# The front of a Fourier and pooling encoder layer: squares, loads and projections in a new order

## The chip, the cores and the metric

One Trainium2 chip, all 8 cores. Each core works on its own share of the tokens and nothing is exchanged between them. The metric is the device time in microseconds of the slowest core. Before: 438.87 us, median of 3 runs (438.52 to 439.13).

## The reference

One encoder layer for two sequences of 2048 and 1024 tokens, width 1024, float32:

```
h = rmsnorm(x, norm1_g);  z = h @ w_in
za, zb = z[..., :512], z[..., 512:]
ya = einsum(real(fft over tokens and over each head's 128 channels)(za), w_fourier)   # 4 heads
yb = einsum(centred_mean(zb, window 2|4|8|16) - zb, w_pool) * pool_scale              # 4 groups
x = x + concat(ya, yb) @ w_out
h = rmsnorm(x, norm2_g)
x = x + (silu(h @ w_gate) * (h @ w_up)) @ w_down
y = rmsnorm(x, normf_g)
```

## The kernel before

Every core owns 384 tokens, six blocks of 64, and computes their output. Each float32 product outside the Fourier sums is made of three matmuls (`three`, L799): both operands are split into a rounded high part (ScalarE, Copy into float32r) and the rest (VectorE, a subtraction), and hi*hi, hi*lo and lo*hi are added in PSUM. Weight tiles of 128 x 1024 go through rings of four buffers (`w_raw`, `w_hi`, `w_lo`).

**The front** works on `xt`, the core's own tokens with a halo of 8 on each side of a block, transposed: 8 k-tiles of 128 x 480.
- SyncE issues nearly all loads from one queue (L346 to L373): half of weight tile 0 (`load_first`), `xt` in eight parts, the other halves of tiles 0 and 1, then for each of 24 chunks of x (128 tokens x 1024) its table every second chunk, its 512 KB, and weight tiles 2 to 5 between chunks by `W_BEFORE_CHUNK`. Chunks from 14 on wait until TensorE has used the chunk 14 before (L367); chunks 11 to 13 lie over `xt_raw` and wait for the own squares (L364, L365).
- GpSimd squares each k-tile of `xt_raw` and adds it to `own_sum` (L384 to L392), then issues the loads of `wp`, `eye` and `share` (L394 to L396). With `own_rstd` made (L434) it scales the four pooled projections (L438) and forms the windowed means (`pool_group`, L405).
- ScalarE (L510 to L534) and VectorE (L660 to L687) split `xt` and the weight tiles, in the same order. Then, in batches of two chunks, ScalarE squares and sums each chunk (`square`), takes a root (`root`), and VectorE makes the reciprocal root in four small steps and scales the batch's table (`scale_tables`, L636). Between the squares ScalarE copies the projections out of PSUM (`stage_zb`, by `STAGE_ZB_AFTER_CHUNK`). `OWN_VAR_AFTER`, `OWN_STD_AFTER` and `OWN_NORM_AFTER` say in which batch's turn the own norm's variance, root, and reciprocal root (`refined_rstd` on 128 x 480) come.
- TensorE projects the four pooled groups one after the other, 24 matmuls each (`project_zb`, L822), with the Fourier weights' mixing after group 1 (L834), sums `own_sum` over the partitions with a matmul on ones (L842), and starts the Fourier sums (`dft`, L845): 24 chunks, eight products each, into all eight banks; a batch waits for its scaled table (L847), the first chunk also for the banks' earlier contents.

Behind the Fourier sums come the projection of the spectra, the mixing of heads, the pooled products, w_out, the FFN and the last norm, none of which the diff touches.

The lists before are

```
W_BEFORE_CHUNK = {0: (2,), 2: (3,), 18: (4,), 22: (5,)}
SPLIT_W_BEFORE = {0: (2,), 1: (3,), 10: (4,), 12: (5,)}
STAGE_ZB_AFTER_CHUNK = {1: 0, 4: 1, 5: 2, 6: 3}
OWN_VAR_AFTER, OWN_STD_AFTER, OWN_NORM_AFTER = 2, 3, 5
```

Of the kernel before, what the change touches and what calls it, by code (L numbers as in the profile page):

```python
# [25 lines left out]
ALU = mybir.AluOpType  # L26
ACT = mybir.ActivationFunctionType

P = 128
CORES = 8  # L30
D = 1024
KT = D // P
# [64 lines left out]
XT_PARTS = 8  # L97
# [58 lines left out]
def encoder(nc, xt, xown, x, table, shares, gains, eye, chan, wf, wp, w_in, w_out, w_gate, w_up, w_down, out):  # L156
    with ExitStack() as ctx:
# [69 lines left out]
        own_sq, own_sum = (sb(f"own_{n}", [P, WIDE]) for n in ("sq", "sum"))  # L227
# [46 lines left out]
        def pool_gain(g):  # L274
# [7 lines left out]
        xt_loaded = [sem(f"xt_loaded{i}") for i in range(XT_PARTS)]  # L282
# [12 lines left out]
        ones_made, own_sq_chain, own_sum_made, own_norm = (  # L295
            sem("ones_made"), sem("own_sq_chain"), sem("own_sum_made"), sem("own_norm"))
# [31 lines left out]
        with nc.Block() as block:  # L328
            @block.sync
            def _(sp):  # L330
# [5 lines left out]
                def load_xt(part):  # L336
                    ks = slice(part * KT // XT_PARTS, (part + 1) * KT // XT_PARTS)
                    sp.dma_start(xt_raw[:, ks, :], xt[:, ks, :]).then_inc(xt_loaded[part], DMA)
# [8 lines left out]
                load_xt(0)  # L347
                load_xt(1)
                load_second(0)
                for part in range(2, XT_PARTS):  # L350
                    load_xt(part)
                load_first(1)
                load_second(1)
                for j in range(CHUNKS):
                    if j == MIX_BEFORE_CHUNK:
                        sp.dma_start(chan_sb[:, :, :], chan).then_inc(mix_loaded, DMA)
                        sp.dma_start(wf_sb[:, :], wf).then_inc(mix_loaded, DMA)
                    for i in W_BEFORE_CHUNK.get(j, ()):
                        load_w(i)
                    if j % BATCH == 0:  # L360
                        b = j // BATCH
                        sp.dma_start(tab[:, j:j + BATCH, :], table[b]).then_inc(tab_loaded[b], DMA)
                    if j == X_RAW - X_OVER_XT:
                        sp.wait_ge(xt_ready, KT)  # L364
                        sp.wait_ge(own_sq_chain, 2 * KT - 1)  # L365
                    if j >= X_RAW:
                        sp.wait_ge(chunk_used, j - X_RAW + 1)  # L367
                    sp.dma_start(x_raw[j % X_RAW][:, :], x[j * P:(j + 1) * P, :]).then_inc(x_loaded[j % X_RAW], DMA)
                for i in range(GROUPS + 2, WOUT):
                    load_w(i)  # L370
                sp.dma_start(res[:, :, :], xown).then_inc(res_loaded, DMA)
# [10 lines left out]
            def _(pool):  # L382

                for k in range(KT):  # L384
                    pool.wait_ge(xt_loaded[k * XT_PARTS // KT], DMA)
                    into = own_sq if k else own_sum
                    if k:
                        pool.wait_ge(own_sq_chain, 2 * k - 1)
                    pool.tensor_tensor(into[:, :], xt_raw[:, k, :], xt_raw[:, k, :], ALU.mult).then_inc(own_sq_chain, 1)
                    if k:  # L390
                        pool.wait_ge(own_sq_chain, 2 * k)
                        pool.tensor_tensor(own_sum[:, :], own_sum[:, :], own_sq[:, :], ALU.add).then_inc(own_sq_chain, 1)  # L392
# [12 lines left out]
                def pool_group(g):  # L405
# [6 lines left out]
                    pool.wait_ge(share_loaded, DMA)  # L412
# [12 lines left out]
                    part = share[:, g, :].rearrange("p (m a t) -> p m a t", a=2, t=B)  # L425
                    for down in range(2):
                        step(pool.tensor_tensor(mean[:, :, down], sums_of[:, :, down, down:down + B], part[:, :, down], ALU.mult))
# [38 lines left out]
            def _(act):  # L466
# [9 lines left out]
                def round_xt(k):  # L476
                    act.wait_ge(xt_loaded[k * XT_PARTS // KT], DMA)
                    act.activation(xt_hi[:, k, :], xt_raw[:, k, :], ACT.Copy, scale=g1(k)).then_inc(xt_hi_done, 1)
# [30 lines left out]

                act.wait_ge(gains_loaded, DMA)  # L510
                round_first(0)
                for k in range(KT):
                    round_xt(k)
                    if k == 1:
                        round_second(0)
                round_first(1)
                round_second(1)
                for b in range(BATCHES + 1):
                    for i in SPLIT_W_BEFORE.get(b, ()):
                        round_w(i)  # L520
                    if b < BATCHES:
                        for j in range(BATCH * b, BATCH * (b + 1)):
                            square(j)
                            if j in STAGE_ZB_AFTER_CHUNK:
                                stage_zb(STAGE_ZB_AFTER_CHUNK[j])
# [79 lines left out]
                act.wait_ge(norm3, 1)  # L605
                act.activation(t_std[:, :], t_var[:, :], ACT.Sqrt).then_inc(norm3, 1)

            @block.vector
            def _(dve):
# [53 lines left out]
                for k in range(KT):  # L663
                    rest_of_xt(k)
                    if k == 1:
                        rest_of_second(0)
                rest_of_first(1)
                rest_of_second(1)
                for b in range(BATCHES + 1):
# [128 lines left out]
            def _(pe):  # L798
# [16 lines left out]
                def wait_input(g, k):  # L815

                    if g == 0:
                        pe.wait_ge(xt_ready, k + 1)
                    if k == KT // 2:
                        pe.wait_ge(w_ready, g + 1)  # L820

                def project_zb(g):  # L822
                    if g < HALVED:
                        pe.wait_ge(first_ready, g + 1)
                    else:
                        pe.wait_ge(w_ready, g + 1)
                    tile(g, bank[g][:, 0:GROUP_WIDE[g]], lambda k: with_halo(xt_hi[:, k, :], g), lambda k: with_halo(xt_lo[:, k, :], g),
                         range(KT), True, True,
                         (lambda k: wait_input(g, k)) if g < HALVED else None).then_inc(w_used, 1)


                for g in range(GROUPS):
                    project_zb(g)
# [6 lines left out]
                pe.wait_ge(ones_made, 1)  # L840
                pe.wait_ge(own_sq_chain, 2 * KT - 1)
# [180 lines left out]
```

## Time and profile before

| | |
|---|---|
| runs | 438.52, 438.87, 439.13 us |
| profiled execution | span 436.9 us on core 2, first to last instruction; the page gives no other time for it |
| spans of the 8 cores | 434.8 to 436.9 us, clocks 0.987 to 0.989 |
| TensorE busy | 413.0 us, 95% |
| VectorE, ScalarE, GpSimd busy | 231.9, 175.2, 100.9 us |
| DMA | 64.19 MB, mean 147 GB/s; 312 to 339 GB/s in the slices from 11 to 76 us |
| chain that ended last | PE 83%, DVE 11%, ACT 3%, DMA 1% |

The page's parts are: busy time by engine, the span in 40 slices, the DMA queues, the chain of work that ended last, and the costliest groups. The timeline lists instructions in order of time, merged where they repeat, with the idle time before them and what ended it in brackets. The windows give busy time, DMA share and GB/s of a stretch. A two-pass float32 matmul (Fourier sums, ones) shows as two instructions.

### The profile page before, as it was taken

What the parts mean: (1) busy time and instruction counts of PE and PEld (TensorE: products, weight loads), DVE (VectorE), ACT (ScalarE), POOL (GpSimd) and SP (SyncE); (2) the same over time, 40 slices, a digit from 0 to 9 for tenths busy, and PEclk for the clock granted to TensorE, in tenths of its full rate; (3) what the DMA queues carried; (4) which work ended last, traced back from release to release, by engine and by line L of the source; (5) the groups of instructions that cost most, each with busy time, mean ns of one, the idle gap of its engine ahead of it and who ended that gap; (6) DMA issues with size and microseconds to landing.
All of it is one profiled execution on the core that took longest, in us unless ns stands there. A gap on an engine that the chain in (4) does not pass through costs nothing.

```text
span 436.9 us, 5982 instructions; the slowest of 8 cores (434.8 to 436.9 us)
## 1 busy us (share of the span) xinstructions
PE 413.0 (95%) x2414; PEld 405.0 (93%) x2414; DVE 231.9 (53%) x334; ACT 175.2 (40%) x261; POOL 100.9 (23%) x98
## 2 busy tenths in 40 slices
PE   0799999999999999999999999999999999999991
PEld 0478999999999999999999999999999999999981
DVE  2982699697499576544435444453543333233204
ACT  3665855284363244433343333334332333322210
POOL 3980089200069201110010011001000011111200
PEclk9999999999999999999999999999999999999995
DMA  7999999325144414543343434434343344431005
GB/s 176 324 329 312 314 328 339 128 81 164 44 146 145 147 46 147 149 141 115 126 138 104 144 106 135 125 117 144 88 132 107 123 132 134 132 111 59 1 0 144
DMA packets 22747, 64.19 MB, mean 147 GB/s; under 512 B 2416, under 2 KB 8176, under 8 KB 22592
## 3 DMA queue, kind: packets, MB, share of 16 engines
q1 hardware_dynamic: 22320, 62.69, 45.9%
q0 software_dynamic: 256, 1.11, 0.9%
q8 instruction: 19, 0.31, 0.3%
q14 instruction: 8, 0.07, 0.0%
q10 hardware_dynamic: 144, 0.01, 0.0%
HBM read 62.23 MB, written 1.57 MB: 146 GB/s over the span
## 4 chain that ended last, share of the span: by engine, by line
PE 83%; DVE 11%; ACT 3%; DMA 1%; issue 1%; DVEq 0%; ACTq 0%
PE bank L801 27%; PE bank L802 27%; PE bank L803 27%; DVE xt_lo L618 3%; PE bank L856 3%; ACT junk L484 1%; DVE tab L644 1%; DMA w_raw<-in_w_in 1%; DVE chunk_rstd L625 1%; DVE y_out L795 1%; DVE own_tmp L623 1%; DVE chunk_var L634 1%; DVE w_lo L613 1%; DVE chunk_rstd L629 1%; DVE chunk_rstd L627 1%
## 5 line engine op out<-in xcount | busy, mean ns | idle before, releaser
L613 DVE TENSOR_TENSOR w_lo<-w_raw,w_hi 128x1024 fp32r<-128x1024 f32 (+1 forms) x82 | 102.7, 1254 | 134.0 <-ACT w_hi L474 134.0
L474 ACT ACTIVATE w_hi<-w_raw 128x1024 fp32r<-128x1024 f32 (+1 forms) x82 | 84.8, 1037 | 89.8 <-PE bank L803 89.0
L801 PE MATMUL bank<-n_hi,w_hi 128*128 128x384 f32 x352 | 119.6, 340 | 0.2 <-DVE n_lo L745 0.2
L803 PE MATMUL bank<-n_hi,w_lo 128*128 128x384 f32 x352 | 119.2, 339 | 0.0
L802 PE MATMUL bank<-n_lo,w_hi 128*128 128x384 f32 x352 | 119.2, 339 | 0.0
L801 PEld LDWEIGHTS bank<-n_hi,w_hi 128*128 128x128 f32 x352 | 66.0, 188 | 0.7 <-DVE n_lo L745 0.5
L802 PEld LDWEIGHTS bank<-n_lo,w_hi 128*128 128x128 f32 x352 | 66.0, 188 | 0.1
L803 PEld LDWEIGHTS bank<-n_hi,w_lo 128*128 128x128 f32 x352 | 66.0, 188 | 0.0
L801 PE MATMUL bank<-h_hi,w_hi 128*128 128x384 f32 x176 | 59.6, 339 | 0.0
L802 PE MATMUL bank<-h_lo,w_hi 128*128 128x384 f32 x176 | 59.6, 339 | 0.0
L803 PE MATMUL bank<-h_hi,w_lo 128*128 128x384 f32 x176 | 59.6, 339 | 0.0
L460 POOL TENSOR_TENSOR silu_r<-silu,rstd 128x384 f32<-128x384 f32 x22 | 22.2, 1009 | 161.8 <-ACT silu L590 161.8
L856 PEld LDWEIGHTS bank<-tab,x_raw 128*128 128x128 f32 x384 | 43.1, 191 | 1.0 <-DVE tab L644 0.6
L856 PE MATMUL bank<-tab,x_raw 128*128 128x130 f32 x384 | 43.3, 275 | 0.4 <-DVE tab L644 0.4
L803 PEld LDWEIGHTS bank<-h_hi,w_lo 128*128 128x128 f32 x176 | 33.0, 188 | 0.0
L801 PEld LDWEIGHTS bank<-h_hi,w_hi 128*128 128x128 f32 x176 | 33.0, 188 | 0.0
L802 PEld LDWEIGHTS bank<-h_lo,w_hi 128*128 128x128 f32 x176 | 33.0, 188 | 0.0
L484 ACT ACTIVATE junk<-x_raw 128x1024 bf16<-128x1024 f32 x24 | 25.3, 1055 | 10.3 <-DMA x_raw<-in_x 9.9
L447 POOL TENSOR_TENSOR sq<-res 128x384 f32<-128x384 f32 x13 | 14.9, 1143 | 61.2 <-DVE res L776 57.3
L801 PE MATMUL bank<-xt_hi,w_hi 128*128 128x396 f32 (+3 forms) x32 | 15.7, 489 | 13.0 <-DVE xt_lo L618 12.7
L590 ACT ACTIVATE silu<-gate_in 128x384 f32<-128x384 f32 x22 | 11.5, 525 | 40.4 <-DVE gate_in L759 40.4
L593 ACT ACTIVATE h_hi<-prod 128x384 fp32r<-128x384 f32 x22 | 11.5, 525 | 38.7 <-DVE prod L765 38.7
(127 smaller groups left out, 483.5 us busy)
## 6 DMA issues: line engine op xcount, KB each, us to landing
x_raw<-in_x SPq DMA_DIRECT2D x24, 512.0 KB, 13.0
w_raw<-in_w_gate SPq DMA_DIRECT2D x22, 512.0 KB, 3.5
w_raw<-in_w_up SPq DMA_DIRECT2D x22, 512.0 KB, 3.5
w_raw<-in_w_down SPq DMA_DIRECT2D x16, 512.0 KB, 3.4
w_raw<-in_w_out SPq DMA_DIRECT2D x8, 512.0 KB, 4.2
w_raw<-in_w_in SPq DMA_DIRECT2D x6, 512.0 KB, 11.3
w_raw<-in_w_down SPq DMA_DIRECT2D x8, 384.0 KB, 3.1
xt_raw<-in_xt SPq DMA_DIRECT2D x8, 240.0 KB, 8.7
```

The lines of the kernel that those rows point to most:

```text
L447: pool.tensor_tensor((sq if d else sq_sum)[:, :], res[:, d, :], res[:, d, :], ALU.mult).then_inc(sq_chain, 1)
L460: pool.tensor_tensor(silu_r[f % 2][:, :], silu[f % 2][:, :], rstd[:, :], ALU.mult).then_inc(silu_scaled, 1)
L474: act.activation(w_hi[i % SPLIT][:, 0:n], w_raw[i % RAW][:, 0:n], ACT.Copy).then_inc(w_hi_done, 1)
L484: act.activation(junk[:, :], x_raw[j % X_RAW][:, :], ACT.Square, accum_out=sums[:, j:j + 1]).then_inc(squares_done, 1)
L590: act.activation(silu[f % 2][:, :], gate_in[f % 2][:, :], ACT.Silu).then_inc(silu_done, 1)
L593: act.activation(h_hi[:, f, :], prod[f % 2][:, :], ACT.Copy).then_inc(h_hi_done, 1)
L613: dve.tensor_tensor(w_lo[i % SPLIT][:, 0:n], w_raw[i % RAW][:, 0:n], w_hi[i % SPLIT][:, 0:n].bitcast(F32), ALU.subtract).then_inc(w_ready, 1)
L618: dve.scalar_tensor_tensor(out=xt_lo[:, k, :], in0=xt_raw[:, k, :], scalar=g1(k), in1=xt_hi[:, k, :].bitcast(F32), op0=ALU.mult, op1=ALU.s ...
L801: pe.matmul(into, hi, m_hi, start=first, stop=False)
L802: pe.matmul(into, hi, m_lo, start=False, stop=False)
L803: return pe.matmul(into, lo, m_hi, start=False, stop=last)
L856: mm = pe.matmul(spectrum(f)[:, :, r, :], x_raw[j % X_RAW][:, f * P:(f + 1) * P], tab[:, j, :].rearrange("p (a t) -> p a t", a=2), start=f ...
```

## The change

- ScalarE squares `xt_raw` in place once a k-tile has been split (`square_own`), GpSimd only adds, seven times; `own_sq` is gone.
- `xt` is loaded in five parts and the halves of weight tiles 0 and 1 are moved among them; tiles 2 and 3, `chan` and `wf` go ahead of all chunks, tile 4 ahead of chunk 21, tile 5 behind all chunks, then `wp` and `eye`, now on SyncE's queue. `share` is issued by GpSimd when `own_rstd` is made.
- TensorE projects groups 0 and 1 together, k-tile by k-tile; the mixing comes after group 2.
- 12 matmuls on ones run first on TensorE, and one Sqrt of a column of ones first on ScalarE.
- The orders on ScalarE and VectorE follow, and the own norm comes a batch earlier.

```diff
-XT_PARTS = 8
+XT_PARTS = ((0, 1), (1, 2), (2, 4), (4, 6), (6, 8))
-W_BEFORE_CHUNK = {0: (2,), 2: (3,), 18: (4,), 22: (5,)}
-SPLIT_W_BEFORE = {0: (2,), 1: (3,), 10: (4,), 12: (5,)}
+W_BEFORE_CHUNK = {21: (4,)}
+SPLIT_W_BEFORE = {11: (4,), 12: (5,)}
-STAGE_ZB_AFTER_CHUNK = {1: 0, 4: 1, 5: 2, 6: 3}
-OWN_VAR_AFTER, OWN_STD_AFTER, OWN_NORM_AFTER = 2, 3, 5
-MIX_BEFORE_CHUNK, MIX_AFTER_GROUP, MIX_AFTER_BATCH = 1, 1, 1
+STAGE_ZB_AFTER_CHUNK = {1: (0, 1, 2), 3: (3,)}
+OWN_VAR_AFTER, OWN_STD_AFTER, OWN_NORM_AFTER = 1, 2, 4
+MIX_AFTER_GROUP, MIX_AFTER_BATCH = 2, 0
+WARM_UP = 12
...
 # SyncE
                 load_first(0)
                 load_xt(0)
+                load_first(1)
                 load_xt(1)
+                load_xt(2)
                 load_second(0)
-                for part in range(2, XT_PARTS):
-                    load_xt(part)
-                load_first(1)
                 load_second(1)
+                load_xt(3)
+                load_xt(4)
+                load_w(2)
+                sp.dma_start(chan_sb[:, :, :], chan).then_inc(mix_loaded, DMA)
+                sp.dma_start(wf_sb[:, :], wf).then_inc(mix_loaded, DMA)
+                load_w(3)
                 for j in range(CHUNKS):
...
                     if j == X_RAW - X_OVER_XT:
-                        sp.wait_ge(xt_ready, KT)
-                        sp.wait_ge(own_sq_chain, 2 * KT - 1)
+                        sp.wait_ge(own_sum_chain, KT - 1)
...
-                for i in range(GROUPS + 2, WOUT):
+                for i in range(GROUPS + 1, WOUT):
                     load_w(i)
+                sp.dma_start(wp_raw[:, :, :], wp).then_inc(wp_loaded, DMA)
+                sp.dma_start(eye_sb[:, :], eye).then_inc(eye_loaded, DMA)
...
 # GpSimd
-                for k in range(KT):
-                    pool.wait_ge(xt_loaded[k * XT_PARTS // KT], DMA)
-                    into = own_sq if k else own_sum
...
-                pool.dma_start(wp_raw[:, :, :], wp).then_inc(wp_loaded, DMA)
-                pool.dma_start(eye_sb[:, :], eye).then_inc(eye_loaded, DMA)
-                pool.dma_start(share[:, :, :], shares).then_inc(share_loaded, DMA)
+                for k in range(1, KT):
+                    pool.wait_ge(own_squares, k + 1)
+                    if k > 1:
+                        pool.wait_ge(own_sum_chain, k - 1)
+                    pool.tensor_tensor(own_sum[:, :], xt_raw[:, 0, :] if k == 1 else own_sum[:, :], xt_raw[:, k, :],
+                                       ALU.add).then_inc(own_sum_chain, 1)
...
                 pool.wait_ge(own_norm, 6)
+                pool.dma_start(share[:, :, :], shares).then_inc(share_loaded, DMA)
...
 # ScalarE
+                def square_own(k):
+                    act.wait_ge(xt_ready, k + 1)
+                    act.activation(xt_raw[:, k, :], xt_raw[:, k, :], ACT.Square).then_inc(own_squares, 1)
+                act.wait_ge(ones_made, 1)
+                act.activation(t_std[:, 0:1], ones[:, 0:1], ACT.Sqrt).then_inc(roots_warm, 1)
+                round_first(0)
                 act.wait_ge(gains_loaded, DMA)
-                round_first(0)
-                for k in range(KT):
+                round_xt(0)
+                round_first(1)
+                for k in (1, 2, 3):
                     round_xt(k)
-                    if k == 1:
-                        round_second(0)
-                round_first(1)
+                round_second(0)
                 round_second(1)
+                for k in (4, 5, 6, 7):
+                    round_xt(k)
+                for k in (0, 1, 2):
+                    square_own(k)
+                round_w(2)
+                for k in (3, 4, 5):
+                    square_own(k)
+                round_w(3)
+                for k in (6, 7):
+                    square_own(k)
...
 # TensorE
+                pe.wait_ge(ones_made, 1)
+                for _ in range(WARM_UP):
+                    pe.matmul(bank[7][:, 0:P], ones[:, :], ones[:, :], start=True, stop=True)
-                for g in range(GROUPS):
-                    project_zb(g)
+                for k in range(KT):
+                    pe.wait_ge(xt_ready, k + 1)
+                    for g in range(HALVED):
+                        mm = project_zb_step(g, k)
+                        if k == KT - 1:
+                            mm.then_inc(w_used, 1)
+                for g in range(HALVED, GROUPS):
+                    pe.wait_ge(w_ready, g + 1)
+                    for k in range(KT):
+                        mm = project_zb_step(g, k)
+                    mm.then_inc(w_used, 1)
                     if g == MIX_AFTER_GROUP:
...
-                pe.wait_ge(own_sq_chain, 2 * KT - 1)
+                pe.wait_ge(own_sum_chain, KT - 1)
```

VectorE has the same order as ScalarE: `rest_of_first`, `rest_of_xt` and `rest_of_second`, then `rest_of_w(2)` and `rest_of_w(3)`. `project_zb_step(g, k)` is the same three matmuls as before; it waits for the first half of tile g at k = 0 and for the second half at k = 4.

## Rows read from the trace of the kernel before

**Rows 1.** Windows: us; PE, PEld, DVE, ACT, POOL busy (x instructions); clock, DMA share, GB/s.

```profile
20.00:25.00 5.00, 4.52 (x12) 2.91 (x12) 5.00 (x4) 2.12 (x4) 4.56 (x5) 1.00 0.98 316
45.00:72.00 27.00, 27.00 (x244) 27.00 (x243) 23.06 (x43) 18.23 (x38) 15.48 (x18) 1.00 1.01 327
```

**Rows 2.** Timeline of PE: start us, busy us, engine, line, operation, [idle before <- releaser].

```profile
23.80 0.71 PE L801 MATMUL bank<-xt_hi,w_hi 128*128 128x408 f32 x1 [0.26 <-DVE w_lo L654]
...
30.40 1.88 PE L838 MATMUL bank<-wf_sb,chan_sb 128*128 128x512 f32 x4
...
42.10 0.97 PE L842 MATMUL bank<-own_sum,ones 128*128 128x480 f32 x2
42.91 32.33 PE L856 MATMUL bank<-tab,x_raw 128*128 128x130 f32 x288
75.63 10.99 PE L856 MATMUL bank<-tab,x_raw 128*128 128x130 f32 x96 [0.40 <-DVE tab L644]
```

**Rows 3.** Timeline of VectorE (DVE), 0 to 92 us.

```profile
13.25 8.89 DVE L618 SCALAR_TENSOR_TENSOR xt_lo<-xt_raw,gain,xt_hi 128x480 fp32r<-128x480 f32 x6
...
25.07 2.23 DVE L613 TENSOR_TENSOR w_lo<-w_raw,w_hi 128x1024 fp32r<-128x1024 f32 x1
...
28.08 1.21 DVE L613 TENSOR_TENSOR w_lo<-w_raw,w_hi 128x1024 fp32r<-128x1024 f32 x1
...
32.14 0.43 DVE L644 TENSOR_TENSOR tab<-tab,chunk_rstd 128x260 f32<-128x260 f32 x1
...
50.58 3.15 DVE L623 RECIPROCAL own_tmp<-own_std 128x480 f32<-128x480 f32 x1
...
55.15 0.66 DVE L629 SCALAR_TENSOR_TENSOR own_rstd<-own_rstd,own_tmp 128x480 f32<-128x480 f32 x1
...
58.90 1.32 DVE L644 TENSOR_TENSOR tab<-tab,chunk_rstd 128x260 f32<-128x260 f32 x1
...
81.67 0.43 DVE L644 TENSOR_TENSOR tab<-tab,chunk_rstd 128x260 f32<-128x260 f32 x1
```

**Rows 4.** Chain of waits, 24 to 43 us: start us, us, what.

```profile
27.57 0.34 PE bank L802
...
28.97 0.20 PE bank L802
```

**Rows 5.** Timeline of ScalarE (ACT), 0 to 92 us.

```profile
6.27 1.28 ACT L504 ACT_TABLE_LOAD   x1 [6.27 <-DMA w_raw<-in_w_in]
...
14.39 1.31 ACT L478 ACTIVATE xt_hi<-xt_raw,gain 128x480 fp32r<-128x480 f32 x2 [0.54 <-DMA xt_raw<-in_xt]
...
17.84 1.06 ACT L474 ACTIVATE w_hi<-w_raw 128x1024 fp32r<-128x1024 f32 x1 [0.70 <-DMA w_raw<-in_w_in]
...
31.05 0.20 ACT L490 ACTIVATE chunk_std<-chunk_var 128x2 f32<-128x2 f32 x1
...
42.30 0.57 ACT L494 ACTIVATE zb<-bank 128x480 f32<-128x480 f32 x1 [3.57 <-PE bank L803]
...
43.90 0.59 ACT L534 ACTIVATE own_std<-own_var 128x480 f32<-128x480 f32 x1
44.40 1.04 ACT L484 ACTIVATE junk<-x_raw 128x1024 bf16<-128x1024 f32 x1
...
50.59 1.06 ACT L484 ACTIVATE junk<-x_raw 128x1024 bf16<-128x1024 f32 x1
...
72.09 1.06 ACT L484 ACTIVATE junk<-x_raw 128x1024 bf16<-128x1024 f32 x1 [0.70 <-DMA x_raw<-in_x]
```

**Rows 6.** Timeline of GpSimd (POOL), 24 to 92 us.

```profile
31.56 0.53 POOL L396 DMA_DIRECT2D share<-in_shares  x1
55.89 4.04 POOL L438 TENSOR_TENSOR zb<-zb,own_rstd 128x396 f32<-128x396 f32 x4 [23.80 <-DVE own_rstd L629]
...
78.75 1.07 POOL L431 TENSOR_TENSOR d_raw<-d_raw,zb 128x384 f32<-128x384 f32 x1
```

**Rows 7.** DMA issues by line: KB each, us to landing.

```profile
share<-in_shares POOLq DMA_DIRECT2D x1, 768.0 KB, 10.4
```

More of the change, by code:

```diff
@@ L226, in encoder @@
         x_raw = [sb(f"x_raw{i}", [P, D]) for i in range(X_RAW - X_OVER_XT)]
-        own_sq, own_sum = (sb(f"own_{n}", [P, WIDE]) for n in ("sq", "sum"))
+        own_sum = sb("own_sum", [P, WIDE])
         tab = sb("tab", [P, CHUNKS, TAB])
@@ L281, in encoder @@
         w_hi_done, w_ready, w_used = sem("w_hi_done"), sem("w_ready"), sem("w_used")
-        xt_loaded = [sem(f"xt_loaded{i}") for i in range(XT_PARTS)]
+        xt_loaded = [sem(f"xt_loaded{i}") for i in range(len(XT_PARTS))]
         xt_hi_done, xt_ready = sem("xt_hi_done"), sem("xt_ready")
@@ L336, in load_xt @@
                 def load_xt(part):
-                    ks = slice(part * KT // XT_PARTS, (part + 1) * KT // XT_PARTS)
+                    ks = slice(*XT_PARTS[part])
                     sp.dma_start(xt_raw[:, ks, :], xt[:, ks, :]).then_inc(xt_loaded[part], DMA)
@@ L425, in pool_group @@
                     part = share[:, g, :].rearrange("p (m a t) -> p m a t", a=2, t=B)
+                    pool.wait_ge(share_loaded, DMA)
                     for down in range(2):
@@ L476, in round_xt @@
                 def round_xt(k):
-                    act.wait_ge(xt_loaded[k * XT_PARTS // KT], DMA)
+                    act.wait_ge(xt_loaded[XT_PART_OF[k]], DMA)
                     act.activation(xt_hi[:, k, :], xt_raw[:, k, :], ACT.Copy, scale=g1(k)).then_inc(xt_hi_done, 1)
@@ L523, in _ @@
                             square(j)
-                            if j in STAGE_ZB_AFTER_CHUNK:
-                                stage_zb(STAGE_ZB_AFTER_CHUNK[j])
+                            for g in STAGE_ZB_AFTER_CHUNK.get(j, ()):
+                                stage_zb(g)
                     if b:
@@ L662, in _ @@
                 rest_of_first(0)
-                for k in range(KT):
+                rest_of_xt(0)
+                rest_of_first(1)
+                for k in (1, 2, 3):
                     rest_of_xt(k)
-                    if k == 1:
-                        rest_of_second(0)
-                rest_of_first(1)
+                rest_of_second(0)
                 rest_of_second(1)
+                for k in (4, 5, 6, 7):
+                    rest_of_xt(k)
+                rest_of_w(2)
+                rest_of_w(3)
                 for b in range(BATCHES + 1):
@@ L813, in tile, with project_zb_step @@
                     return mm
[L815 to L819, printed above, removed]
+                def project_zb_step(g, k):
+                    if k == 0 and g < HALVED:
+                        pe.wait_ge(first_ready, g + 1)
+                    if k == KT // 2 and g < HALVED:
                         pe.wait_ge(w_ready, g + 1)
[L822 to L829, printed above, removed]
-                for g in range(GROUPS):
-                    project_zb(g)
+                    at = slice(k * P, (k + 1) * P)
+                    return three(bank[g][:, 0:GROUP_WIDE[g]], w_hi[g][:, at], w_lo[g][:, at],
+                                 with_halo(xt_hi[:, k, :], g), with_halo(xt_lo[:, k, :], g), k == 0, k == KT - 1)
+                pe.wait_ge(ones_made, 1)
[12 more added lines that the diff above has]
+                    mm.then_inc(w_used, 1)
                     if g == MIX_AFTER_GROUP:
```

17 lines of the change are left out of this document (4 added, 13 removed).

## The prediction, made before the changed kernel was run

> **What bounds the kernel now.** I read the spans first: the slowest core spans 436.9 us, the rest lie within 2.1 us of it and at one clock, so core 2 stands for all. The two-pass matmul rows and the windows come next. From 45 to 72 us TensorE is busy in every microsecond while the DMA engines are at 1.01 of their time, moving 327 GB/s [rows 1]: the Fourier stage is bound by TensorE with the loads right behind it. In the timeline of PE, the Fourier sums start at 42.91 us and run to 86.62 with one gap of 0.4 us before 75.63, where PE waited for a scaled table [rows 2]. Past that TensorE stays full and nothing of the change touches it, so the question is by how much the end of the Fourier sums moves.
>
> Before 42.9 us there are two stretches. Up to 23.80, when group 1 starts, TensorE follows VectorE: six `xt_lo` take 8.89 us, 1.48 each [rows 3], while GpSimd is busy 4.56 of 5 us [rows 1]; an instruction of the same form and 128x480 alone takes 0.66 [rows 3]. The squares on GpSimd thus hold back the split. Then it is bound by TensorE: groups 1 to 3, the mixing and the sum on ones. Here its clock matters. 408 columns take 0.34 us at 27.57 and 0.20 at 28.97 [rows 4]: 1.2 GHz, then 2.4. It had run without a gap since 23.80, and with gaps before. (The granted clock reads 1.00 in these windows [rows 1], so the level is read from the pace.)
>
> **The change, step by step.**
>
> *Table load and warming.* Before, 1.28 us of table load follow the first landing at 6.27 [rows 5]. The Sqrt at about 1 us takes it out of the way, and Copy and Square run on the same table afterwards, as they do behind the root at 31.05. So the first split is 1.3 us earlier. The 12 matmuls on ones are 24 instructions; one with 130 columns takes 32.33/288 = 0.112 us at the high level [rows 2], so 2.7 us together, 5.4 at the low one, from about 1.1 us: over by 6.5, while TensorE has nothing before about 8.3. Cost nothing; the cover is the wait for the first load.
>
> *Loads and split.* Bytes ahead of weight tile 2 are the same (3456 KB), so it lands at 17.84 as before [rows 5], and the last `xt` part where the halves of tile 1 did before, between the Copies from 14.39 [rows 5] and 17.84, at about 16.5. Two Copies of `xt` take 1.31 us [rows 5], so ScalarE ends them at 17.8; VectorE, with GpSimd quiet, needs 0.7 more: last k-tile ready at 18.5. TensorE, at six matmuls a k-tile, ends groups 0 and 1 at 19.9 at the high level. At the low one it falls behind (2 us a k-tile), turns high in the gapless part, and ends near 22.
>
> *Tile 2.* ScalarE now has three squares ahead of it, 3 x 0.65, then 1.06 [rows 5]: 20.8. VectorE takes 1.21 alone and 2.23 beside GpSimd [rows 3]. GpSimd's adds start at 19.1, when the second square is made, so I take 2.2: group 2 starts at 23.0 whichever level the pair ran at. Bounds 22.0 and 23.5.
>
> *Groups 2 and 3.* Mixing, one group, then another took 42.10 - 30.40 = 11.7 us [rows 2]; the same three blocks, in another order, end at 34.7. Tile 3 sits behind 896 KB more, 3 us at 316 GB/s, and is not needed before 29.5. The own sum's seven adds end about 27, under group 2; so does SyncE's wait for them, chunks 11 to 13 being called at 30 or later. TensorE is **7.4 us early** here, where it was at 42.1.
>
> *First table.* Here 1.3 us go back. Before, the root of batch 0 ran at 31.05, in the middle of the groups. Now ScalarE has `stage_zb(3)` ahead of it, after chunk 3, and that waits for group 3. From the group's end: 0.2 to begin and 0.5 for the copy (42.10, 42.30, next at 42.77), then root to scaled table 1.5 (31.05 to 32.57 [rows 3, 5]): sums begin at +2.1, before it was +0.8 (42.91).
>
> *Own norm.* It takes VectorE 50.58 to 55.81, 5.2 us, and table 5 behind it was ready only at 60.22 [rows 3], 4.4 later, when TensorE wanted it at 42.91 + 5 x 3.59 = 60.9 (nine batches in 32.33 us [rows 2]). It just fitted. Now only four batches of sums cover it. ScalarE after group 3's end: copy, root and six squares 1.24 apart (44.40 to 50.59 are five steps [rows 5]) and own_std 0.5 (43.90 to 44.40): root 3 at +8.6, its table at +10.1, norm made at +15.2. TensorE wants table 4 at 2.1 + 4 x 3.59 = +16.5. If it takes 4.4 us as before, it is there at +19.6, a wait of 3.1. But GpSimd first issues `share`, 0.53 us [rows 6], before its four scalings of 1.01 each. VectorE's four little steps go in 0.2 each when GpSimd is quiet, so two or three slip through first: about 2.5 us, table at +17.7, a wait of 1.2. The sums (8 more batches, 28.7) then end at +46.4 to +48.3, which is 81.1 to 83.0 instead of 86.6.
>
> The Trainium skill, "SBUF — State Buffer", section "SBUF: two separate sides", calls the pair of ports that VectorE and GpSimd share an exclusive lock, held for the whole instruction by whoever starts first. By that rule the steps that begin during the `share` issue pay nothing and the later ones wait one scaling each, so the sum would be the 81.1; by the row of table 5 alone it would be 83.0.
>
> *`share` itself.* 10.4 us to landing [rows 7], from +15.8; GpSimd waits for it after the first window add, some 5 us, in which VectorE is free of it. Its work of 24 us (55.89 to 79.82 [rows 6]) ends near 80 again; the pooled differences are read by ScalarE only behind the rounding of the spectra, after the sums' end at 82. Hidden; if that cover went, each us of it would cost one.
>
> *Loads at the end.* Tile 5, `wp` and `eye`, 832 KB, leave the path to the last chunk: 0.85 MB at 327 GB/s [rows 1] is 2.6 us. It landed at 72.09 [rows 5], now 69.5. The ring does not hold it back: chunk 22 is called when chunk 8 is used, near 55. Behind it lie one square (1.25), the variance and table 10, the rest of tile 5 beside GpSimd (2.2, now together with tile 4's right before) and table 11. From 60.22 to 82.10 VectorE made six tables and two weight rests: (21.9 - 4.4)/6 = 2.9 a table. So 1.25 + 2.9 + 2.2 + 2.9 = 9.2, table 11 at 78.7, sums end at 82.3.
>
> *Sum.* The later of 81.1 and 82.3: the sums end at 82.3 instead of 86.6, **4.3 us earlier**. Of 7.4 gained before them, 1.3 go to the first table, and 1.8 to the own norm and the last tables. The span goes from 436.9 to 432.6. The runs stand 1.6 to 2.2 us above that span, and I keep that distance: 438.87 - 4.3 = 434.6 us.
>
> **Rivals.**
>
> *A: the whole front gain arrives.* If table 4 is not late and the tail behind the last chunk is 6.8 us, the sums start at 36.8 and end 12 x 3.59 later at 79.9: 432.2 us. For it: VectorE gets 5 quiet us during the wait for `share`. Against it: the tail was 10.0 us before (72.1 to 82.1). Chance 0.14.
>
> *B: the clock falls ahead of group 2.* If the pair ran high and ended at 19.9, TensorE idles 3 us before 23.0. Starting at the low level, it runs some 4 us (23.80 to 28 [rows 2, 4]) at 0.34 instead of 0.20 a matmul: 12 matmuls, 1.6 us. The sums then end at 82.7 to 84.7: 435.0 to 437.0, say 436.3. For it: the engine ran low for as long as it had gaps, up to 23.80. Against: if the warming fails, the pair ends at 22 without gaps and group 2 starts high. Chance 0.14. The Trainium skill, "TensorE: Matmul & The Clock Gate", section "HAM oscillation — how this bites in real kernels", describes bursts of matmuls between waits for loads that each start at the half clock; the warming matmuls would then buy nothing that lasts, and group 2 would pay these 1.6 us.
>
> *C: the loads do not get earlier.* If the DMA engines, full from 10 us on, land the last chunk at 72.1 all the same (other loads interleave with it), 9.2 more give table 11 at 81.3 and the end at 84.9: 437.2. Chance 0.11.
>
> *D: slower.* The warming does nothing and the level stays low through groups 2 and 3, as it did up to 27.6 before [rows 4]. Price: 24 x 0.14 = 3.4, for 480 columns 24 x (0.40 - 0.22) = 4.3, the mixing 0.8: 8.5 us, an end of group 3 at 43.2, sums ending near 90.5, 442.8 us. It turns slower than before once group 3 ends after 38.3 to 40.2. Against: the run from 23.0 has no gap to keep it down. Chance 0.05.
>
> *That it changes nothing* would need the table load, the contention and the order all to be hidden; TensorE's chain shows they are not up to 23.8.
>
> **How the numbers follow.** Forecast 0.50 (433.5 to 435.9), A 0.14, B 0.14, C 0.11, D 0.05, and 0.06 for what I have not named, half of it within 0.2% (0.9 us, about what a measurement of this kernel can tell from no change). Faster: 0.50 + 0.14 + 0.13 + 0.09 + 0.01 = 0.87; same 0.06 (from B, C and the unnamed); slower 0.07. The range runs from A to C, 432.2 to 437.3; outside lie D, half of the unnamed and the edges of A and C.
>
> **What would show it.** In the changed profile: no table load behind the first landing; `xt_lo` at 0.7 us; the last one near 18.5; group 2 from 23.0 (its pace tells B); group 3 ends at 34.7; sums begin 2.1 later; an idle PE of 1 to 3 us before the fifth batch; last square at 69.5; sums end at 82.3; from there to the end 350.3 us as before. The forecast fails if the sums start before 35.5 or after 38.5, or if PE has no wait inside them, or if the stretch behind them changes its length.

## The result, and the profile after

The change makes the kernel slower by a quarter of a per cent: 22 runs of each, ratio 1.0026 (95% interval 1.0017 to 1.0034). That is 1.1 us more, where the prediction had 4.3 us less. (In 12 of the changed kernel's 22 executions, and in nearly all of e1, e2, e3, e8 and e9 below, the granted clock of some or all cores is 0.81 for some 160 us, which costs some 15 us; all ratios but e1's leave such executions out, and rows are read from cores or stretches without it.)

The spans of the changed kernel, core by core (the profile's list of cores; on 4 and 5 the granted clock is 0.81 from 21 us on):

```profile
core 0: 436.7 us, clock 0.979
...
core 3: 438.1 us, clock 0.972
core 4: 450.6 us, clock 0.920
core 5: 451.0 us, clock 0.923
```

I read core 0 of both kernels. Before, its span was 436.1 us and its Fourier sums ran from 42.21 to 85.93. The cores do not start together, so the gain of one core against itself is not the kernel's: on the slowest core of each kernel the sums run from 42.91 to 86.62 before (core 2) and from 37.03 to 87.87 after (core 3), which is 5.9 us gained at the start and 1.25 lost at the end; the spans, 436.9 and 438.1, differ by 1.2. The timeline of PE of the changed kernel, beside [rows 2]:

```profile
1.06 5.08 PE L849 MATMUL bank<-ones 128*128 128x128 f32 x24 [1.06 <-DVE ones L678]
...
21.97 0.47 PE L823 MATMUL bank<-xt_hi,w_hi 128*128 128x432 f32 x1 [1.21 <-DVE w_lo L631]
...
26.85 1.88 PE L866 MATMUL bank<-wf_sb,chan_sb 128*128 128x512 f32 x4
...
33.80 0.96 PE L869 MATMUL bank<-own_sum,ones 128*128 128x480 f32 x2
36.04 14.56 PE L883 MATMUL bank<-tab,x_raw 128*128 128x130 f32 x128 [1.27 <-DVE tab L662]
55.31 31.21 PE L883 MATMUL bank<-tab,x_raw 128*128 128x130 f32 x256 [4.71 <-DVE tab L662]
```

The front did what was forecast: the sum on ones comes 7.6 us earlier (33.80; on core 0 it was 41.40), and the Fourier sums begin 6.2 earlier. Then four batches run, and TensorE waits 4.71 us for the table of the fifth (4.71 or 4.72 on all cores but 4 and 5, which run at 0.81 and wait 1.94). The sums end at 86.52, 0.6 later than before, and the 350.2 us behind them are the same in both kernels (436.7 - 86.52, 436.1 - 85.93). So the whole gain is lost inside the sums, which take 50.5 us from first to last where they took 43.7.

VectorE in that wait, beside [rows 3]:

```profile
48.18 0.66 DVE L647 SCALAR_TENSOR_TENSOR own_rstd<-own_rstd,own_tmp 128x480 f32<-128x480 f32 x1
...
49.02 0.16 DVE L643 SCALAR_TENSOR_TENSOR chunk_rstd<-chunk_tmp 128x2 f32<-128x2 f32 x1
49.22 0.16 DVE L645 TENSOR_TENSOR chunk_rstd<-chunk_rstd,chunk_var 128x2 f32<-128x2 f32 x1
49.41 5.31 DVE L647 SCALAR_TENSOR_TENSOR chunk_rstd<-chunk_rstd,chunk_tmp 128x2 f32<-128x2 f32 x1
54.83 0.43 DVE L662 TENSOR_TENSOR tab<-tab,chunk_rstd 128x260 f32<-128x260 f32 x1
...
78.84 0.43 DVE L662 TENSOR_TENSOR tab<-tab,chunk_rstd 128x260 f32<-128x260 f32 x1
```

GpSimd at the same time, beside [rows 6]:

```profile
49.14 0.72 POOL L434 DMA_DIRECT2D share<-in_shares  x1 [19.91 <-DVE own_rstd L647]
49.88 4.02 POOL L438 TENSOR_TENSOR zb<-zb,own_rstd 128x396 f32<-128x396 f32 x4
53.87 0.82 POOL L418 TENSOR_TENSOR window<-zb 128x390 f32<-128x390 f32 x1
58.86 1.34 POOL L426 TENSOR_TENSOR d_raw<-window,share 128x192 f32<-128x192 f32 x2 [4.16 <-DMA share<-in_shares]
```

An instruction on two columns, 0.16 us when nothing is in its way, lasts 5.31. It begins while GpSimd issues the load of `share` and ends at 54.72, within 0.03 us of the end of GpSimd's fifth instruction behind that issue (53.87 + 0.82). VectorE is held for a whole run of GpSimd's work, not for one instruction of it. The chain of waits agrees (start us, us, what):

```profile
49.39 0.02 issue
49.41 5.32 DVE chunk_rstd L647
...
54.83 0.44 DVE tab L662
55.27 0.04 issue
55.31 1.88 PE bank L883 x7
```

The windows show the rest (us; PE, PEld, DVE, ACT, POOL busy with counts; granted clock, DMA share, GB/s):

```profile
50.00:52.00 2.00, 0.60 (x6) 0.41 (x4) 2.00 (x1) 1.16 (x4) 2.00 (x3) 1.00 1.02 330
52.00:54.00 2.00, 0.00 (x0) 0.00 (x0) 2.00 (x1) 0.18 (x2) 2.00 (x3) 0.84 1.04 351
54.00:56.00 2.00, 0.69 (x3) 0.69 (x4) 1.78 (x7) 0.63 (x2) 0.70 (x1) 0.50 0.98 335
56.00:58.00 2.00, 2.00 (x11) 2.00 (x11) 1.60 (x9) 1.85 (x5) 0.00 (x0) 0.50 0.94 296
58.00:60.00 2.00, 2.00 (x11) 2.00 (x10) 1.06 (x6) 1.04 (x2) 1.14 (x2) 0.50 1.01 337
60.00:62.00 2.00, 2.00 (x19) 2.00 (x18) 0.34 (x2) 1.35 (x5) 1.92 (x3) 0.95 1.00 320
```

TensorE stands still from 50.6 to 55.31, and the granted clock falls from 1.00 to 0.50, which is 1.2 GHz. For the first 5 us behind the wait 11 matmuls go in 2 us instead of 19 or 20. The last eight batches take 31.21 us where 8 x 3.59 = 28.7 would do: another 2.5 us. The sum: 6.2 us gained at the start, 4.9 to the wait (55.31 less 36.04 less 4 x 3.59) and 2.5 to the clock, against 0.6 of waits before, is a loss of 0.6, as measured on this core.

### The profile page after: what moved, and what is told of

It is laid out like the page before. It is cut to its first block, busy times and chain, and to the rows that moved or that the text cites. A ratio compares the mean times of both kernels' runs of the same rounds, so it can differ in the third digit from the quotient of the medians.

```text
span 451.0 us, 6027 instructions; the slowest of 8 cores (436.7 to 451.0 us)
## 1 busy us (share of the span) xinstructions
PE 430.7 (95%) x2438; PEld 424.7 (94%) x2438; DVE 224.2 (50%) x334; ACT 178.4 (40%) x269; POOL 89.1 (20%) x88
## 4 chain that ended last, share of the span: by engine, by line
PE 88%; DVE 4%; ACT 3%; DMA 3%; SPq 1%; issue 1%; DVEq 0%; ACTq 0%
PE bank L823 26%; PE bank L824 26%; PE bank L825 26%; PE bank L883 8%; DMA xt_raw<-in_xt 3%; ACT junk L484 2%; DVE chunk_rstd L647 1%; DVE y_out L817 1%; DVE own_tmp L641 1%; DVE w_lo L631 1%; PE bank L866 0%; SPq L341 0%; ACT xt_raw L513 0%; ACT xt_hi L478 0%; ACT L624 0%
## 5 line engine op out<-in xcount | busy, mean ns | idle before, releaser
L823 PE MATMUL bank<-n_hi,w_hi 128*128 128x384 f32 x352 | 120.9, 343 | 0.0
L825 PE MATMUL bank<-n_hi,w_lo 128*128 128x384 f32 x352 | 120.5, 342 | 0.0
L824 PE MATMUL bank<-n_lo,w_hi 128*128 128x384 f32 x352 | 120.5, 342 | 0.0
L823 PEld LDWEIGHTS bank<-n_hi,w_hi 128*128 128x128 f32 x352 | 67.4, 191 | 0.3 <-issue 0.2
L824 PEld LDWEIGHTS bank<-n_lo,w_hi 128*128 128x128 f32 x352 | 67.4, 192 | 0.2 <-issue 0.2
L825 PEld LDWEIGHTS bank<-n_hi,w_lo 128*128 128x128 f32 x352 | 67.4, 191 | 0.0
L883 PEld LDWEIGHTS bank<-tab,x_raw 128*128 128x128 f32 x384 | 51.4, 223 | 4.2 <-DVE tab L662 4.2
L883 PE MATMUL bank<-tab,x_raw 128*128 128x130 f32 x384 | 51.8, 308 | 3.0 <-DVE tab L662 3.0
L823 PE MATMUL bank<-y_hi,w_hi 128*128 128x384 f32 x64 | 23.5, 368 | 0.0
```

Of the source, the lines that this page charges most:

```text
L823: pe.matmul(into, hi, m_hi, start=first, stop=False)
L824: pe.matmul(into, hi, m_lo, start=False, stop=False)
L825: return pe.matmul(into, lo, m_hi, start=False, stop=last)
L883: mm = pe.matmul(spectrum(f)[:, :, r, :], x_raw[j % X_RAW][:, f * P:(f + 1) * P], tab[:, j, :].rearrange("p (a t) -> p a t", a=2), start=f ...
```

## The experiments

**Theory.** VectorE's step is held because the issue of `share` stands directly ahead of five gapless GpSimd instructions, and the low clock follows from the wait. **Rivals.** GpSimd's arithmetic alone does it, with or without the issue; or the own norm simply comes one batch too soon; or the late tables at the end (tile splits, last chunk) would set the end anyway. All edits are against the changed kernel unless another is named.

What came out, over the eight cores of each profiled execution (medians of the start and end of the Fourier sums; third column the last of the small steps, L647 in the changed kernel, of the first table behind the own norm; all us). Without cores 4 and 5 the changed kernel's medians are 36.5 and 86.8.

```
                      sums start  sums end   held step  ratio to the kernel before (95%)
before                   41.3       85.4        -
after                    36.6       87.2       5.31     1.0026 (1.0017 to 1.0034)
e4_no_warm               36.2       86.3       5.3      1.0022 (1.0010 to 1.0033)
e5_pool_waits            35.8       83.2       0.16     0.9946 (0.9929 to 0.9963)
e7_memset                36.4       81.8       0.16     one run: 434.79 us beside 438.95
e10_two_memsets          36.4       82.3       0.16     one run: 435.58 us beside 438.99
e13_pool_squares         38.2       82.7       0.16     one run: 435.55 us beside 438.99
e11_wait_tail            35.9       81.1       0.16     0.9917 (0.9901 to 0.9932)
e12_early_wait_tail      35.7       81.5       0.16     0.9921 (0.9898 to 0.9943)
```

No verdict is drawn from the times of e1, e2, e3, e8 and e9, so the ratios that were expected of them stay untested or rest on one run; they are read by stage. The long step is no accident of one core: it lasts 5.30 to 5.34 us on all 32 cores of the changed kernel, e1, e3 and e4, the four in which the issue stands directly ahead of the scalings, and no small step between 44 and 70 us lasts over 1.13 on any core of the others.

### The own norm one batch later

```
-OWN_VAR_AFTER, OWN_STD_AFTER, OWN_NORM_AFTER = 1, 2, 4
+OWN_VAR_AFTER, OWN_STD_AFTER, OWN_NORM_AFTER = 1, 2, 5
```

> OWN_NORM_AFTER is 5 again instead of 4, all else as changed. Five batches cover the own norm. If the length of the locked step is what counts, the wait moves to batch 5 and is still near 4 us (norm made at 51.3, table 5 at 58, wanted at 53.9), and the ratio is 0.999 to 1.002. If the cover of four batches alone was too short, the wait is 0 to 1.8 us and the ratio 0.990 to 0.996.

VectorE, then PE, in the timelines of core 0:

```profile
51.71 5.33 DVE L647 SCALAR_TENSOR_TENSOR chunk_rstd<-chunk_rstd,chunk_tmp 128x2 f32<-128x2 f32 x1
```
```profile
57.62 31.26 PE L883 MATMUL bank<-tab,x_raw 128*128 128x130 f32 x224 [3.63 <-DVE tab L662]
```

The held step moves along with the norm and the wait is 3.63 us at batch 5 instead of 4.71 at batch 4. One more batch of cover buys 1.1 us of wait, so the norm's place is not the cause. The granted clock fell to 0.50 behind this wait on seven of the eight cores, and not on core 1. The time (ratio 1.0389, 1.0367 to 1.0412) missed what was expected, and says nothing of the wait: from 66 to 69 us on, the granted clock of every core was 0.81.

### The issue taken out: `share` loaded early

```
+                pool.dma_start(share[:, :, :], shares).then_inc(share_loaded, DMA)
                 pool.wait_ge(own_norm, 6)
-                pool.dma_start(share[:, :, :], shares).then_inc(share_loaded, DMA)
```

> GpSimd issues share ahead of its wait for the own norm, at about 29 us, all else as changed. If the issue of share just ahead of the scalings is what made VectorE's step 5.3 us long, the step takes about 1 us as it did before the change, table 4 is ready 4.4 us behind the norm and TensorE waits 2.6 us instead of 4.7; ratio 0.997 to 1.000. If any run of GpSimd instructions behind one another locks VectorE out, the step stays at 4 to 5 us, and so does the wait; ratio 1.001 to 1.004.

VectorE of core 0:

```profile
49.09 0.89 DVE L643 SCALAR_TENSOR_TENSOR chunk_rstd<-chunk_tmp 128x2 f32<-128x2 f32 x1
50.01 0.84 DVE L645 TENSOR_TENSOR chunk_rstd<-chunk_rstd,chunk_var 128x2 f32<-128x2 f32 x1
50.88 1.02 DVE L647 SCALAR_TENSOR_TENSOR chunk_rstd<-chunk_rstd,chunk_tmp 128x2 f32<-128x2 f32 x1
52.00 1.32 DVE L662 TENSOR_TENSOR tab<-tab,chunk_rstd 128x260 f32<-128x260 f32 x1
```

Without the issue, the scalings begin at 49.00 and each step waits for about one of them. The table is ready 4.4 us behind the norm, as before the change [rows 3], the wait on core 0 is 2.71 us, and the granted clock stays at 1.00 from 50 to 60. So the issue makes of four waits one long one, 2.0 us longer. The shorter wait is not safe for the clock: on cores 0, 3 and 4 it stayed at 1.00, on 1, 2, 5, 6 and 7 it fell to 0.50 for 2 to 6 us. The window of core 1, which waited 2.71 us as core 0 did:

```profile
54.00:56.00 2.00, 1.57 (x7) 1.57 (x8) 1.93 (x5) 1.34 (x4) 1.92 (x4) 0.50 0.99 326
```

### TensorE kept busy in the wait

```
+FILL = 22
...
+                    if j == 4 * BATCH:
+                        for _ in range(FILL):
+                            pe.matmul(bank[7][:, 2 * SPEC:2 * SPEC + 120], ones[:, :], ones[:, 0:120], start=True, stop=True)
```

> 22 matmuls on ones go into unused columns ahead of batch 4, to keep TensorE busy through the wait; nothing else changes. Theory (the wait of 4.7 us also drops the clock to 1.2 GHz for the 4.5 us behind it, which costs 2.5 us): table 4 is as late as before, but the 256 matmuls behind it take 28.7 us instead of 31.2, and the ratio falls from 1.003 to about 0.997. Rival (the slow pace behind the wait has another cause, such as the loads): 31 us again, ratio 1.003.

The result of these matmuls is read by nobody. The step is held as before (5.33 us); PE of core 0, whose clock is undisturbed:

```profile
49.17 5.07 PE L894 MATMUL bank<-ones 128*128 128x120 f32 x44
54.08 28.86 PE L884 MATMUL bank<-tab,x_raw 128*128 128x130 f32 x256
```

The 256 matmuls take 28.86 us instead of 31.21. On none of the eight cores does the granted clock fall there. This separates the two costs: 2.35 us were the clock's, and they come from the standstill. From first to last the sums take 48.2 us instead of 50.5. The spans of cores 0 to 3 are 433.1 to 434.4; they were 436.7 to 438.1 in the changed kernel.

### GpSimd waits for the table behind the issue

```
                 pool.dma_start(share[:, :, :], shares).then_inc(share_loaded, DMA)
+                pool.wait_ge(tab_scaled, 5)
```

> One wait is added to the changed kernel: GpSimd, having issued share, waits until table 4 is scaled before its own scalings. Theory (VectorE was locked out by GpSimd's gapless run, 5.3 us in one step of table 4): the step takes 0.2 us, table 4 is ready 1.5 us behind the own norm (50.3 us on the core where it was 55.2), TensorE waits under 0.5 us before batch 4, its level stays high, and the sums end 3 to 4 us earlier, set by the last tables at 79; 435.5 to 437 us, ratio to before 0.992 to 0.996. Rival (the loads set the last tables, and the wait was only slack): the wait goes, but comes back before later batches, ratio 1.001 to 1.004.

VectorE, GpSimd and PE of core 2:

```profile
49.21 0.16 DVE L648 SCALAR_TENSOR_TENSOR chunk_rstd<-chunk_rstd,chunk_tmp 128x2 f32<-128x2 f32 x1
49.47 0.43 DVE L663 TENSOR_TENSOR tab<-tab,chunk_rstd 128x260 f32<-128x260 f32 x1
```
```profile
48.94 0.72 POOL L434 DMA_DIRECT2D share<-in_shares  x1 [19.91 <-DVE own_rstd L648]
50.00 4.05 POOL L439 TENSOR_TENSOR zb<-zb,own_rstd 128x396 f32<-128x396 f32 x4 [0.34 <-DVE tab L663]
```
```profile
35.83 18.14 PE L884 MATMUL bank<-tab,x_raw 128*128 128x130 f32 x160 [1.27 <-DVE tab L663]
54.39 14.56 PE L884 MATMUL bank<-tab,x_raw 128*128 128x130 f32 x128 [0.42 <-DVE tab L663]
69.59 3.84 PE L884 MATMUL bank<-tab,x_raw 128*128 128x130 f32 x32 [0.64 <-DVE tab L663]
75.38 7.42 PE L884 MATMUL bank<-tab,x_raw 128*128 128x130 f32 x64 [1.95 <-DVE tab L663]
```

The step starts 0.27 us behind the start of the issue, as in the changed kernel, and lasts 0.16: the issue alone does not hold it. With 0.34 us of idle GpSimd, the table goes through ahead of the scalings. The wait before the fifth batch is gone and the sums end 4.0 us earlier, 3 to 4 being expected. This one added wait turns 1.0026 into 0.9946: the mechanism is shown by removing it. What is left on this core, besides 0.42 us before the sixth batch, are waits of 0.64 and 1.95 us for tables 9 and 10, counted from 0; table 11 is in time.

### Something else in the issue's place

```
                 pool.dma_start(share[:, :, :], shares).then_inc(share_loaded, DMA)
                 pool.wait_ge(own_norm, 6)
+                pool.memset(window[1][:, :], 0.0).then_inc(filled, 1)
+                pool.wait_ge(filled, 1)
```

The load is called early, as in e2. e10 clears `window[0]` too. The two buffers are written anew before they are read.

> share is issued early; between the own norm and the four scalings GpSimd clears a window buffer of 128x480 instead of issuing share (a write that nothing reads). Theory A (any short GpSimd instruction that shifts the first scaling to half a microsecond behind the norm brings VectorE's third step under the run of scalings): one step of table 4 takes 4 to 5.5 us, table 4 is ready 6 us behind the norm. Theory B (the issue of a load by GpSimd ahead of the scalings is needed): no step above 1.4 us, table 4 ready 4 to 5 us behind the norm.

> As the run with one cleared buffer, but two are cleared, so that the first scaling comes about 1.0 us behind the norm, as in the changed kernel, and VectorE's third step of table 4 (0.57 us behind the norm) is asked for while GpSimd is in the instruction ahead of the scalings. Theory A (the phase alone lets the run of scalings starve the step): one step of 4 to 5.5 us, table 4 ready 6 us behind the norm. Theory B (the issue of a load directly ahead of the scalings is needed): no step above 1.4 us, table 4 ready 2 to 5 us behind the norm.

GpSimd and VectorE of e10, core 1:

```profile
51.16 0.49 POOL L437 MEMSET window<- 128x480 f32 x1
51.74 4.11 POOL L442 TENSOR_TENSOR zb<-zb,own_rstd 128x396 f32<-128x396 f32 x4
```
```profile
51.23 0.16 DVE L651 SCALAR_TENSOR_TENSOR chunk_rstd<-chunk_rstd,chunk_tmp 128x2 f32<-128x2 f32 x1
51.50 0.43 DVE L666 TENSOR_TENSOR tab<-tab,chunk_rstd 128x260 f32<-128x260 f32 x1
```

In both kernels the step lasts 0.16. In e7 it begins as the memset ends, 0.08 us ahead of the scalings; in e10 it begins under a memset, 0.51 us ahead of them, in the changed kernel under the issue, 0.47 ahead. So the moment alone does not do it: a memset there does not hold VectorE, and the issue of a load followed by the scalings does. A memset only writes; a short instruction that also reads was not put there. In e7 waits of 0.18, 0.91 and 0.26 us are left, and its 434.8 us, one run, are the time that was forecast. Neither run shows what inside the pair of engines is held, so the long step is pinned to a pattern (issue, then a gapless run) and not to a circuit.

### No warming

```
-WARM_UP = 12
+WARM_UP = 0
```

> WARM_UP = 0, else as changed. Groups 0 and 1 run at 1.2 GHz up to some 4 us into their gapless part and end near 22 us instead of 20; group 2 starts at the same time or up to 0.5 us later, since it waits for the rest of tile 2 anyway. Sums start within 0.5 us of the changed kernel, ratio 1.001 to 1.004. Rival (the warming counts): group 2 starts at the low level, sums start 1.5 us later or more, ratio 1.005 or more.

PE of core 0 (the first row at the pace of 1.2 GHz, the second at that of 2.4), then of core 1 of the changed kernel, with the warming:

```profile
12.48 0.53 PE L824 MATMUL bank<-xt_lo,w_hi 128*128 128x396 f32 x1
...
19.05 0.34 PE L823 MATMUL bank<-xt_hi,w_hi 128*128 128x396 f32 x1
...
55.77 30.45 PE L883 MATMUL bank<-tab,x_raw 128*128 128x130 f32 x256 [4.71 <-DVE tab L662]
```
```profile
13.08 0.53 PE L824 MATMUL bank<-xt_lo,w_hi 128*128 128x396 f32 x1
```

Without the warming the pair of groups runs low until 14.5 on core 0 and ends at 21.5 instead of 20.8. Over the cores that is no effect of it: the pair ends between 19.9 and 21.8 without the warming and between 20.0 and 22.0 with it, and the sums do not start later (36.2 against 36.6). With it, only cores 0, 4 and 5 run the whole pair at the high pace; on the other five, 8 to 17 of its matmuls run at the low one, and their granted clock is 0.50 for 2 to 6 us between 8 and 17 us. The ratio, 1.0022, is that of the changed kernel. The warming holds on three cores of eight and buys nothing that is measured.

### An earlier start, and a freer end

e8 loads `share` early, has GpSimd wait for table 4 and moves group 3's copy behind the first root. e9 adds to that the splits of weight tiles 4 and 5 moved behind the last table (the added lines are ScalarE's; VectorE has the same with `rest_of_w(i)`):

```
-STAGE_ZB_AFTER_CHUNK = {1: (0, 1, 2), 3: (3,)}
+STAGE_ZB_AFTER_CHUNK = {1: (0, 1, 2), 4: (3,)}
```
```
-SPLIT_W_BEFORE = {11: (4,), 12: (5,)}
+SPLIT_W_BEFORE = {}
+                    if b == BATCHES:
+                        for i in (4, 5):
+                            round_w(i)
```

> GpSimd issues share early and waits for table 4 before the scalings, and group 3 is copied out of PSUM after chunk 4 instead of chunk 3, so that root 0 does not wait for it. The sums start 0.8 us behind group 3 instead of 2.2 and the own norm is 1.2 us earlier. Theory (the tables behind the last chunk now set the end): the sums still end within 1 us of the run with the added wait alone, ratio 0.991 to 0.996. Rival (TensorE's start sets the end): 1.4 us earlier, ratio 0.990 to 0.992.

> The run before it, and the splits of weight tiles 4 and 5 on ScalarE and VectorE come behind the last table instead of ahead of tables 10 and 11. If VectorE's 3.6 us of rests are what makes the last tables late, tables 10 and 11 are ready 2 and 3 to 4 us earlier, and the sums end 1.5 to 3 us earlier than in that run, ratio 0.985 to 0.991. If the landing of the last chunk sets them, under 0.7 us.

In e8 the sums begin 0.8 us behind group 3's end, without a wait, at 33.94. But they then wait 1.65 and 1.44 us before the fifth and sixth batch: the 1.3 us that the first table costs are not the ones that count. The tail edit does move the tables. In e9 the last two tables are ready at 72.5 and 74.3 on core 0, 1.7 and 2.2 us earlier than in e8 (2 and 3 to 4 were expected); over the cores, 1.0 and 2.1. The sums end at 80.1 on core 0, and at 81.8 to 83.7 on the three others whose clock never is 0.81. Of times, one run of each can be used: 435.94 us for e8 and 436.11 for e9 beside 438.95, which is 0.993 and 0.994. That is within e8's 0.991 to 0.996 and outside e9's 0.985 to 0.991, so what the tail edit is worth is read from e11.

### The combinations

e11 is e5 with the tail edit; e12 has `share` early as well; e13 is e5 with the own squares back on GpSimd, in a buffer of their own.

> The changed kernel with GpSimd's wait for table 4, and the splits of tiles 4 and 5 behind the last table. If these two splits delay tables 10 and 11, both are 2 to 4 us earlier than with the wait alone, the sums end 2 us earlier or more, ratio 0.986 to 0.991. If the last chunk's landing sets them, the ratio stays at 0.993 to 0.996.

> The same, with share issued early, so that GpSimd does not stop for it. Its work then ends 3 to 4 us earlier, but it stands beside VectorE without a break where tables 6 to 8 are made. If that break is worth something, the ratio is up to 0.004 above the run without it; if not, equal within 0.002.

> The changed kernel with GpSimd's wait for table 4, but the own squares are made by GpSimd again, into a buffer of their own. If GpSimd's squares are what held the split back, each rest of xt takes 1.5 us again instead of 0.7, the last k-tile is ready 2 to 4 us later, and the own sum is not ready before about 30 us; group 2 starts 1 to 3 us later. If the loads alone set the front, the rests take 1.5 us but the last k-tile and group 2 come within 0.7 us of the run with ScalarE's squares.

The last wait of e11, PE of core 0, then of e13, PE and VectorE of core 0:

```profile
74.61 7.42 PE L890 MATMUL bank<-tab,x_raw 128*128 128x130 f32 x64 [0.41 <-DVE tab L666]
```
```profile
38.13 18.14 PE L882 MATMUL bank<-tab,x_raw 128*128 128x130 f32 x160 [1.27 <-DVE tab L661]
56.68 25.29 PE L882 MATMUL bank<-tab,x_raw 128*128 128x130 f32 x224 [0.42 <-DVE tab L661]
```
```profile
15.89 5.96 DVE L635 SCALAR_TENSOR_TENSOR xt_lo<-xt_raw,gain,xt_hi 128x480 fp32r<-128x480 f32 x4
```

e11 is 0.8% faster than the kernel before, the best of all; over the cores its tables 10 and 11 are ready 2.1 and 3.1 us earlier than in e5, as expected (2 to 4), and the sums end 2.1 earlier. Its 0.9917 is just outside the 0.986 to 0.991 expected, which its interval reaches. e12 equals it. e13, one run, is the telling one: with GpSimd squaring, each `xt_lo` takes 1.5 us again and the sums start 2.4 us later than in e5, yet they end no later (82.7 against 83.2). The squares on ScalarE, 2.4 us of the front's gain, are hidden: an earlier start meets tables that follow the last chunks' landings.

## Why the prediction was wrong, step by step

- **Table load and split: right.** The load is at 1.18, the first Copy at the landing; `xt_lo` takes 0.71 (0.7), the last one ends at 17.96 (18.5).
- **Tile 2 and groups 2 and 3: right, a little better.** Group 2 from 21.97 (23.0, bound 22.0), the sum on ones 7.6 us early on core 0 (7.4), though the medians of the cores are only 6.1 apart. Rival B's fall of the clock ahead of group 2 did not come: the granted clock is 1.00 there and matmuls of 432 columns follow 0.20 us apart. That the warming keeps the pair high was right on three cores only (e4), without a price.
- **First table: right.** Sums at +2.2 (+2.1). That these 1.3 us are a price was too much, as e8 shows.
- **Own norm: this is the step that failed.** The norm was made at +15.0 (+15.2), but table 4 came at +21.5 instead of +17.7 to +19.6, a wait of 4.71 us instead of 1.2 to 3.1. The issue of `share` was booked as help ("two or three steps slip through first"). Three did, in 0.16 each, one of them during the issue; the fourth was held for all that GpSimd did next. The upper bound, 4.4 us as before, held where the issue was elsewhere (e2). No row of before has the issue directly ahead of the scalings [rows 6], so the bound should have reached to the whole run of GpSimd behind the issue: the four scalings of [rows 6] and a window add, some 5 us.
- **The clock inside the sums: not foreseen.** A fall was weighed only ahead of group 2. The wait itself made one, 2.5 us more on core 0; e2 shows it on five of eight cores behind waits of 2.71 to 3.22 us, where the forecast itself allowed a wait of up to 3.1.
- **`share`: right.** GpSimd stands 4.16 us for it (5) and ends at 78.7 (near 80), hidden.
- **Loads at the end: right.** The last chunk's square is at 69.01 (landing 69.5), table 11 at 79.27 (78.7). But this bound was never reached: the sums were past it. In e5 the last tables do set the end, table 10 and not 11: its waits are 0.64 and 1.95 us on core 2, and the end 83.2 over the cores (82.3).
- **Behind the sums: right**, 350.2 us as before.
- **The sum.** 82.3 became 86.5 by the wait (55.31 + 28.7 = 84.0) and the clock (2.5). Slower had 0.07, most of it for a low level through groups 2 and 3 (rival D), which did not happen; the mechanism that did was not among the rivals. With the held step gone the forecast is nearly met: 0.9946 in e5, and 434.8 us in one run of e7, where it said 0.990 and 434.6 us.

The Trainium skill, "SBUF — State Buffer", section "SBUF: two separate sides", has the lock held for the whole instruction by whoever starts first, and by the prediction's reading of it steps begun during the issue paid nothing (the 81.1). The trace agrees for the step at 49.22, begun during the issue (0.16 us), and in e2, where each step waits for about one scaling. It differs for the step at 49.41, which also began during the issue and was held over five instructions more; the measurement decides.

The Trainium skill, "TensorE: Matmul & The Clock Gate", section "HAM oscillation — how this bites in real kernels", has bursts between waits start at half clock. The trace agrees behind the 4.71 us wait (granted 0.50 on all six cores that ran at 1.00), and in e2, behind waits of 2.71 to 3.22 us, on five cores of eight; ahead of group 2, where the prediction weighed it, there was no fall. The rival's word that the warming buys nothing that lasts came true on five cores of the changed kernel, without its 1.6 us at group 2.

## What to carry to other kernels

Don't let GpSimd issue a load directly ahead of a gapless run while VectorE has small chained steps that TensorE waits for; one wait of GpSimd on those steps costs 0.3 us and gave back 4. Price a standstill of TensorE with the clock behind it, here 2.5 us on 4.7, and read it on every core, as the same wait can cost the level on one and not on the next. Before an earlier start is built, find what sets the stage's end: here the last chunks' landings and the tile splits among their tables, so moving two splits (e11 against e5) ended the sums 2.1 us earlier, some 0.3%, and the squares and the warming gave nothing that was measured.

## What the runs showed of the hardware

- A VectorE instruction on 128x2 took 5.31 us beside five GpSimd instructions directly behind the issue of a load, on 32 cores of 32; 0.16 when that issue was followed by a wait, or when memsets stood in its place; 0.8 to 1.0 when nothing stood there.
- 4.7 us without a matmul brought the granted clock to 0.50 for the next 5 us, on all 14 cores of the changed kernel and e4 that ran at 1.00; 3.6 us did on 7 of 8 (e1), 2.7 to 3.2 us on 5 of 8 (e2), and 1.95 us, one batch behind a wait of 1.11, on core 4 of e5.
- 24 instructions of warming, over by 5.4 to 6.5 us, kept the next matmuls at the high pace on three cores of eight; on five the pace fell back to the low one for some us (e4 has none, and ends the pair as early).
- In before's record the granted clock reads 1.00 up to 28 us although the matmuls are 0.34 us apart [rows 1, 4]; in e4 they ran at that pace until 14.5. The level at the start of a program has to be read from the pace.
- Open: a granted clock of 0.81 for about 160 us, on two, four or all eight cores, in many executions of some of these kernels and few of others. In the traces it began near 20, 60 or 63 to 69 us. None of the 16 executions of e5, e11 and e12 had it, and 25 of the 27 of e1, e2, e3, e8 and e9; nothing tried here says why.
